# RWKV blocks: squaring before the masked K; attention's copies before the root of the head norm

## The edit

In the RWKV block, L's raw product moves to banks 4 and 5 and is made second, K's moves to banks 6 and 7 and is made third. VectorE makes BM, LM and Pm first and KM after them. The product of KM with V (`akv`) and ScalarE's copy of it move from ahead of the first squaring into the second level. In the head norm, VectorE runs `prep` ahead of its wait for ScalarE's root.

```diff
                 raw(2, bt)
                 for hh in range(4):
                     j, r = hh // 2, slice(64 * (hh % 2), 64 * (hh % 2) + 64)
-                    i = mm(ps[0:nt, 6 + hh % 2, nt * j:nt * j + nt], AR[r, j, 0, tk], bt[r, j, tk], start=True, stop=True)
+                    i = mm(ps[0:nt, 4 + hh % 2, nt * j:nt * j + nt], AR[r, j, 0, tk], bt[r, j, tk], start=True, stop=True)
                 i.then_inc(s["wL_full"], 1)
+                raw(6, kt)
                 fill(0, 0, 2)
...
                 fill(0, 2, 4)
                 pe.wait_ge(s["P_up"], n("P_up"))
-                pe.wait_ge(s["T_up"], n("T_up"))
-                for hh in range(4):
-                    i = mm(ps[0:nt, 7, 64 * hh:64 * hh + 64], KM[0:nt, hh, 0, 0:nt], TV[0:nt, 64 * hh:64 * hh + 64],
-                           start=True, stop=True)
-                i.then_inc(s["akv_full"], 1)
...
                     fill(0 if lv < 3 else 1, *((4, 6), (6, 8), (0, 2), (2, 4), (4, 6))[lv - 1])
+                    if lv == 2:
+                        pe.wait_ge(s["T_up"], n("T_up"))
+                        for hh in range(4):
+                            i = mm(ps[0:nt, 7, 64 * hh:64 * hh + 64], KM[0:nt, hh, 0, 0:nt], TV[0:nt, 64 * hh:64 * hh + 64],
+                                   start=True, stop=True)
+                        i.then_inc(s["akv_full"], 1)
                     pe.wait_ge(s["Y_up"], n("Y_up"))
+                    if lv == 1:
+                        pe.wait_ge(s["KM_made"], n("KM_made"))
...
                 fn(TBK[0:nt], ps[0:nt, 3, :].rearrange("p (c k) -> p c k", c=2), ACT.Copy).then_inc(s["T_up"], 1)
-                act.wait_ge(s["akv_full"], n("akv_full"))
-                fn(AV[0:nt, :, 1, :], ps[0:nt, 7, 0:256].rearrange("p (h k) -> p h k", h=4), ACT.Copy) \
-                    .then_inc(s["akv_up"], 1)
...
                     if lv == 2:
+                        act.wait_ge(s["akv_full"], n("akv_full"))
+                        fn(AV[0:nt, :, 1, :], ps[0:nt, 7, 0:256].rearrange("p (h k) -> p h k", h=4), ACT.Copy) \
+                            .then_inc(s["akv_up"], 1)
                         sigmoid(l, 2, 3 * b)
...
-                for bank, dst, signal in ((2, BM, "BM_made"), (4, KM, "dve_step")):
+                masked(2, BM).then_inc(s["BM_made"], 1)
+                dve.wait_ge(s["BM_made"], n("BM_made"))
                 dve.wait_ge(s["wL_full"], n("wL_full"))
...
                 n("P_up")
+                masked(6, KM).then_inc(s["KM_made"], 1)
...
                 then(v.tensor_tensor(oT, oT, gate_g, ALU.mult))
+                prep()
                 dve.wait_ge(s["gn_rt"], n("gn_rt"))
...
                 head_norm()
-                prep()
```

More of the change, by code:

```diff
@@ L723, in rwkv_block, with raw @@
                 levels = 5 if cs == 64 else 4
-                for bank, lhs in ((2, bt), (4, kt)):
+                def raw(bank, lhs):
                     for hh in range(4):
@@ L729, in rwkv_block @@
                     i.then_inc(s["wBK_full"], 1)
+                raw(2, bt)
                 for hh in range(4):
                     j, r = hh // 2, slice(64 * (hh % 2), 64 * (hh % 2) + 64)
-                    i = mm(ps[0:nt, 6 + hh % 2, nt * j:nt * j + nt], AR[r, j, 0, tk], bt[r, j, tk], start=True, stop=True)
+                    i = mm(ps[0:nt, 4 + hh % 2, nt * j:nt * j + nt], AR[r, j, 0, tk], bt[r, j, tk], start=True, stop=True)
                 i.then_inc(s["wL_full"], 1)
+                raw(6, kt)
                 fill(0, 0, 2)
@@ L1706, in rwkv_block, with masked @@
                 upper4 = upper.unsqueeze(1).to_broadcast([nt, 2, 2, nt])
-                for bank, dst, signal in ((2, BM, "BM_made"), (4, KM, "dve_step")):
+                def masked(bank, dst):
                     dve.wait_ge(s["wBK_full"], n("wBK_full"))
@@ L1712, in rwkv_block @@
                                             upper4, ALU.mult)
[L1713 to L1717, removed]
+                    return i
+                masked(2, BM).then_inc(s["BM_made"], 1)
+                dve.wait_ge(s["BM_made"], n("BM_made"))
                 dve.wait_ge(s["wL_full"], n("wL_full"))
                 for par in range(2):
-                    v.tensor_tensor(LM[0:nt, par::2, 0:nt], ps[0:nt, 6 + par, 0:2 * nt].rearrange("p (j t) -> p j t", j=2),
+                    v.tensor_tensor(LM[0:nt, par::2, 0:nt], ps[0:nt, 4 + par, 0:2 * nt].rearrange("p (j t) -> p j t", j=2),
                                     c_("lower", nt, nt).unsqueeze(1).to_broadcast([nt, 2, nt]), ALU.mult)
```

## The program it belongs to

```python
def rwkv_mixer(za, shift_prev, wkv0, p, l):
    ...
    def step(S, inp):
        r_t, w_t, k_t, v_t, kk_t, a_t = inp
        sa = jnp.einsum('bhvk,bhk->bhv', S, -kk_t)
        S = (S * w_t[:, :, None, :] + sa[..., None] * (kk_t * a_t)[:, :, None, :]
             + v_t[..., None] * k_t[:, :, None, :])
        return S, jnp.einsum('bhvk,bhk->bhv', S, r_t)

    xs = tuple(jnp.moveaxis(t, 1, 0) for t in (r, decay, k, v, kk, a))
    wkv, o = lax.scan(step, wkv0.astype(f32), xs)
    o = jnp.moveaxis(o, 0, 1)
    mu = jnp.mean(o, axis=-1, keepdims=True)
    var = jnp.mean(jnp.square(o - mu), axis=-1, keepdims=True)
    o = (o - mu) * lax.rsqrt(var + A_GN_EPS) * p['a_ln_w'][l] + p['a_ln_b'][l]
    o = o + jnp.sum(r * k * p['a_rk'][l], axis=-1, keepdims=True) * v
    y = o.reshape(B_, T, MIX_W) * g
    return y.astype(za.dtype), za[:, -1:], wkv
```

## The kernel as it stood

| what | value |
|---|---|
| median of 3 runs | 2118.09 us (2114.66 to 2121.19) |
| the profiled execution's own time, and its span | 2115.37 us, 2113.5 us |
| TensorE matmuls, busy | 2031.6 us, 96% of the span |
| VectorE, ScalarE busy | 1420.0 us (67%), 1023.4 us (48%) |
| mean granted TensorE clock | 0.976 |
| 100 to 300 us (layer 0's blocks and head norm), TensorE busy | 96.78 and 90.52 of 100 us |
| 800 to 900 us (layer 1's last blocks and head norm), TensorE busy | 91.10 of 100 us |
| TensorE's wait for VectorE's last operand copy, line 1595 | 5.2 us in each layer |

### One profiled run, no edit

One profiled execution on the slowest core, in us unless ns is written; L12 is line 12 of the kernel. 1 busy time (PEld: TensorE's weight loads), 2 busy tenths in 40 slices (PEclk: granted clock), 3 DMA queues, 4 the chain that ended last, 5 costly groups with the idle time before them and its releaser, 6 DMA issues.

```text
span 2113.5 us, 27278 instructions
## 1 busy us (share of the span) xinstructions
PE 2031.6 (96%) x10340; PEld 1643.8 (78%) x10340; DVE 1420.0 (67%) x1750; ACT 1023.4 (48%) x1174; POOL 140.6 (7%) x108
## 2 busy tenths in 40 slices
PE   7999899989998999899989999999999999999998
PEld 5778566789997778666778787888878788787886
DVE  1453347277873443347278898988889888898987
ACT  1321243143331321134157676767677676776765
POOL 2000000154540000000000000000000000000000
PEclk9999999999999999899979999999999999999999
DMA  7321103324443321103349898999988999998995
GB/s 276 127 75 60 65 31 120 146 102 158 172 156 122 124 96 60 66 30 120 139 153 359 338 354 331 357 347 341 344 338 358 344 347 345 339 354 334 359 346 211
DMA packets 61577, 467.33 MB, mean 221 GB/s; under 512 B 7592, under 2 KB 7848, under 8 KB 9744
## 3 DMA queue, kind: packets, MB, share of 16 engines
q1 hardware_dynamic: 58896, 459.86, 57.7%
q0 software_dynamic: 2560, 5.85, 0.8%
HBM read 462.66 MB, written 3.02 MB: 220 GB/s over the span
## 4 chain that ended last, share of the span: by engine, by line
PE 92%; DVE 5%; ACT 2%; issue 1%; POOL 0%; DMA 0%; DVEq 0%; ACTq 0%; POOLq 0%
PE ps L504 13%; PE ps L961 10%; PE ps L966 10%; PE ps L963 10%; PE ps L651 8%; PE ps L986 5%; PE ps L992 5%; PE ps L987 5%; PE ps L672 3%; PE ps L852 2%; PE ps L856 2%; PE ps L859 2%; PE ps L930 1%; PE ps L974 1%; PE ps L875 1%; PE ps L876 1%
## 5 line engine op out<-in xcount | busy, mean ns | idle before, releaser
L1907 DVE TENSOR_TENSOR ring_r<-ring,unit_hi 128x2048 fp32r<-128x2048 f32 x288 | 652.9, 2290 | 111.0 <-ACT unit_hi L1383 108.5
L1383 ACT ACTIVATE unit_hi<-ring 128x2048 fp32r<-128x2048 f32 x288 | 542.7, 1913 | 0.0
L961 PE MATMUL ps<-unit_hi,hg_hi 128*128 128x512 f32 x896 | 251.2, 402 | 0.6 <-issue 0.6
L963 PE MATMUL ps<-unit_hi,hg_lo 128*128 128x512 f32 x896 | 241.8, 392 | 0.0
L651 PE MATMUL ps<-h,ring 128*128 128x288 f32 x768 | 222.1, 429 | 6.9 <-DVE arena L1595 5.2
L504 PE MATMUL ps<-h,ring 128*128 128x288 f32 x832 | 209.9, 415 | 9.7 <-DVE h L1499 9.7
L966 PE MATMUL ps<-ring_r,hg_hi 128*128 128x512 f32 x772 | 211.7, 396 | 0.0
L504 PEld LDWEIGHTS ps<-h,ring 128*128 128x128 f32 x832 | 161.5, 195 | 56.5 <-issue 11.5
L963 PEld LDWEIGHTS ps<-unit_hi,hg_lo 128*128 128x128 f32 x896 | 168.9, 189 | 37.2
L961 PEld LDWEIGHTS ps<-unit_hi,hg_hi 128*128 128x128 f32 x896 | 161.0, 189 | 35.6 <-issue 5.1
L651 PEld LDWEIGHTS ps<-h,ring 128*128 128x128 f32 x768 | 144.6, 199 | 48.2 <-DVE arena L1595 5.5
(11 more groups left out here) (385 smaller groups left out, 2819.5 us busy)
## 6 DMA issues: line engine op xcount, KB each, us to landing
ring<-in_w_exp SPq DMA_DIRECT2D x288, 1024.0 KB, 4.8
ring<-in_w_mix SPq DMA_DIRECT2D x44, 1536.0 KB, 6.7
unit<-in_w_exp SPq DMA_DIRECT2D x48, 1024.0 KB, 4.8
ring<-in_w_ffn SPq DMA_DIRECT2D x22, 1536.0 KB, 6.6
rel_table<-rel_row POOLq DMA_DIRECT2D x8, 256.0 KB, 9.1
const<-in_const SPq DMA_DIRECT2D x1, 1186.0 KB, 8.4
x<-in_xT SPq DMA_DIRECT2D x1, 1152.0 KB, 5.3
out_yT<-x SPq DMA_DIRECT2D x4, 288.0 KB, 2.2
```

Of the source, the lines that this page charges most:

```text
L961: mm(out, hg_hi[:, hp, 4 * w + k, :], hi[:, 512 * k:512 * k + 512], start=(w == 0 and k == 0), stop=False)
L963: mm(out, hg_lo[:, hp, 4 * w + k, :], hi[:, 512 * k:512 * k + 512], start=False, stop=False)
L1383: fn(unit_hi(q), unit(q), ACT.Copy).then_inc(s["uhi_made"], 1)
L1907: v.tensor_tensor(unit_lo(q), unit(q), unit_hi(q).bitcast(F32), ALU.subtract).then_inc(s["ulo_made"], 1)
```

## Forecast, written ahead of the run

The prediction took TensorE to bound both places, so only its waits could be won: 5.5 + 1 + 8.2 = 14.7 us, taken as 14 us because some may come back, giving 2104 us, range 2097 to 2112.

## On the chip

The edit saved 1.0% of the run time.

The kernel after the change takes 2092.85 us (median of 4 runs, 2091.93 to 2094.73) against 2116.8 us (median of 4 runs, 2114.66 to 2121.19) before: a ratio of 0.9895, 95% interval 0.9881 to 0.9908, so about 1% faster: 22 us by the ratio, 24 us by the two medians.

What follows compares the result with a forecast made beforehand.

Steps and rivals of the forecast that it cites:

- The blocks: RWKV blocks: TensorE squares at once instead of waiting for ScalarE's last operand copy; nearly all of 5.5 us over six blocks.
- The KM product as a filler: Blocks' level 2: the moved KM product (1.08 us) fills TensorE's brief wait for VectorE's copy; perhaps another 1 us.
- The head norm: Head norm: with copies first, TensorE resumes at about 891.9 us, not 895.95; 4.1 us a layer, 8.2 us together.
- What was feared: Blocks and attention: late sigmoid and reciprocal stall TensorE, old waits return elsewhere; about 2130 us, slower given 0.03.
- The reciprocal: Head norm: y_0 about 2 us later, near 897.2, its product near 901.2, nothing waits; feared case: attention stalls, both layers.
- ScalarE's sigmoid: Blocks' level 2: behind the KM product, may give some back; feared case: stalls next gate tile about 1.3 us per block.
- The expert stage: Expert stage: keeps DMA and TensorE both full, but starts as much earlier as the time won before it.

## Review

### Why the prediction was too small

**What made the kernel faster.** Two things, of which one was foreseen. TensorE stands still 13.6 us less: 5.5 us in the RWKV blocks and 8.1 us in the two head norms. And it runs attention, which follows the head norm, at a higher clock, worth another 8.4 us of its busy time. The second part is shown apart from the first: in the kernel before, with nothing moved, eight throwaway products per layer put into the 5.2 us wait behind the head norm made the kernel 8.3 us faster (2105.72 against 2114.06 us, ratio 0.996, 0.9948 to 0.9972), though TensorE left that wait no earlier.

**The blocks: 5.5 us expected, and so it came.** The step was that TensorE, once the product of KM with V is out of the way, need not wait for ScalarE's last operand copy and squares at once. That wait is gone in all six blocks: TensorE stands still 5.5 us less there. Pm, made ahead of KM's masks, is ready in time. With the blocks reordered and VectorE's operand copies (`prep`) left behind the head norm, the kernel took 2107.79 us against 2113.95 us, 6.2 us less.

**The KM product as a filler, about 1 us expected.** The step was that this product, moved into the second level, fills a short wait of TensorE for VectorE's copy. There was no such wait: in layer 0's second block, at full clock in both traces, TensorE stood still for 1.64 us before, 1.08 us of it ahead of the KM product and 0.56 us at the block's start, and the 0.56 us is still there after. Over the whole span before, its list of waits has no entry at the products of Pm (line 770), where that copy is awaited. That block went from 42.22 to 40.83 us, and the 0.31 us beyond the wait came from busy time (40.58 to 40.27 us). If the four blocks of 128 tokens gained as much each, that is about 1.2 us, an estimate from this one block; if so, the size came near the forecast's by luck. Over the whole stretches of the blocks it does not show: they are 5.5 us shorter together, as much as the waits alone.

**The head norm, where the forecast failed.** The step was: TensorE resumes at 891.9 us instead of 895.95, so 4.1 us a layer, 8.2 us together. The wait did shrink as forecast, from 5.18 to 1.05 us, ended by ScalarE's last copy. But the term was mis-sized: it priced the wait by its length alone and put the lower clock behind it at nothing. From the head norm's second sum to the end of attention, layer 0 got 6.30 us shorter and layer 1 10.21 us, 16.5 us together in place of 8.2. In layer 1 the 16 matmuls behind the wait took 4.89 us at a mean granted clock of 0.59, and 3.05 us at 1.00 once the wait was short; in layer 0 the 16 behind it went from 9.14 to 7.13 us. With VectorE's copies moved ahead of its wait for the head norm's root, and the blocks as before, the kernel took 2098.39 us, 15.6 us less than before. With only the blocks reordered, which keeps the wait, layer 1's attention stayed 132.86 us long (before 132.87), so an earlier start by itself brought nothing.

The Trainium skill has the mechanism on its page "TensorE: Matmul & The Clock Gate", in the section "HAM oscillation — how this bites in real kernels": a long wait between groups of matmuls lets the clock gate throttle TensorE to half rate, and the next group starts slow. The trace agrees: the eight matmuls of line 600, attention's first score products in layer 1, took 1.23 us soon after the 5.18 us wait and 0.72 us soon after the 1.05 us one.

In layer 1 the part right behind the wait could have been read from the trace of before: two matmuls of line 651 took 1.33 us right behind the wait, and the like two took 0.75 us in layer 0 at 267.40 us, where the wait ahead of them is 0.69 us. With layer 0's, the part right behind the waits is 3.9 us of the 8.4 (1.84 and 2.01 us). Nothing in that comparison tells of the other 4.5 us.

**What was feared did not happen.** The reciprocal, now behind `prep`, was to make y_0, the head norm's result, 2 us later. It came 1.9 us later, counted from the head norm's second sum, and was still 2.2 us early for its product; the forecast had left 4.0 us. ScalarE's sigmoid, now behind the KM product, delayed no gate tile: TensorE's list of waits has no new entry but what is left of the two head norm waits, 1.0 us each, and 0.16 us at a product of line 672. The expert stage started 23.1 us earlier and ended 23.1 us earlier, so DMA took nothing back.

**What stays open.** The other 4.5 us of the clock's gain came mostly 45 and 100 us behind layer 1's moved copies, at waits of 2.05 and 3.44 us for VectorE that are unchanged. It came at both in each of the three traces where the 5.2 us wait was cut to 1.05 us or filled down to 1.30 us. It came at neither with only the blocks reordered. With six throwaway products, which left 2.27 us of the wait, it came at the later of the two alone. There is one trace of each kernel, but the times need the later part too: eight products made the kernel 8.3 us faster, and the matmuls right behind the two waits account for 3.8 us of that. Why an earlier wait bears on a later one is not shown. Another 1.2 us of the span was won ahead of the blocks, where nothing was changed.

### What to carry to other kernels

On a kernel that TensorE bounds, price a wait of TensorE by its length plus what the matmuls behind it lose at the lower clock: compare their durations, and the granted clock of that stretch, with the same matmuls elsewhere. Here a 5.2 us wait, cut by 4.1 us, was worth 6.3 us in one layer and 10.2 us in the other; the 4.1 us and the matmuls right behind the wait account for 6.1 and 6.0 us of these, and the rest showed only in the runs. Where a wait can't be shortened, useful work moved into it, and even throwaway matmuls, can pay: eight products in each of two such waits won 8.3 us, and six in each, which left 2.27 us of each wait, 2.7 us.

### What was not expected of the hardware

In layer 1 the clock far behind the 5.2 us wait was higher too, once that wait was cut or filled. Behind a 3.44 us wait 100 us later, the same in both kernels, a product took 2.10 us in the kernel before and 1.13 us in the kernel after. The windows view around the 2.05 us wait and around the 3.44 us wait (same columns), before and then with the old wait filled by eight throwaway products:

```profile
940.00:950.00 10.00, 7.95 (x39) 0.83 0.00 0
995.00:1012.00 17.00, 13.25 (x59) 0.72 0.00 0
```

```profile
935.00:944.00 9.00, 6.95 (x43) 1.00 0.00 0
987.00:1003.00 16.00, 12.18 (x65) 0.89 0.00 1
```

TensorE stands still for the same 2.05 us in the first row of both, and the granted clock is 0.83 in one and 1.00 in the other, although the code differs only in the two 5.2 us waits, layer 1's some 45 us earlier. With six products it is 0.83 around the 2.05 us wait, as before, and 0.90 around the 3.44 us wait (936 to 946 and 991 to 1008 us in that trace). The runs show this, and not why.
